# Two-tile rectified blocks, later lower additions, earlier copies, and taps on VectorE in a two-layer mixer and FFN kernel

## The chip, the cores and the metric

The kernel runs on one Trainium2 chip, on 8 cores. Each core computes one of the 8 batch elements, and no data passes between cores. A core has TensorE (PE in the profile), VectorE (DVE), ScalarE (ACT), GpSimd (POOL), SyncE (SP) and 16 DMA engines. DMAs are issued by SP, ACT and POOL, and the profile writes SPq, ACTq and POOLq for the issuing instructions. The metric is the time on the device, in microseconds, of the slowest core.

## The reference, cut to what matters

The input x is 8 x 2048 x 1024. Two layers follow each other. Each has a mixer of four groups of 256 columns and an FFN of width 4096.

```python
for l in range(2):
    h = rms_norm(x, pre_mix_norm[l])
    z = einsum('bsd,de->bse', h, w_in[l])      # split into 13 parts
    y_conv = conv_group(...)   # sigmoid gate, causal depthwise conv of 31 taps, layer_norm, silu
    y_pool = pool_group(...)   # means over the last 2, 4, 8, 16 tokens, minus the token, a small matmul
    y_sgu = sgu_group(...)     # gelu, layer_norm, masked 128x128 mixing over tokens
    y_nsa = nsa_group(...)     # compressed, selected and windowed attention, 4 heads of 64
    mix = concatenate([y_conv, y_pool, y_sgu, y_nsa], axis=-1)
    x = x + rms_norm(einsum('bse,ed->bsd', mix, w_out[l]), post_mix_norm[l])
    h = rms_norm(x, pre_ffn_norm[l])
    f = square(relu(einsum('bsd,df->bsf', h, ffn_w1[l])))
    x = x + rms_norm(einsum('bsf,fd->bsd', f, ffn_w2[l]), post_ffn_norm[l])
```

## The kernel before

**Tiling.** The 2048 tokens of a core are cut into four groups of 512. A unit is one group in one layer, so there are eight: u = 0 to 3 are layer 0, u = 4 to 7 are layer 1, and g = u % 4 is the group. The mixer of unit u runs on every engine beside the FFN of unit v = u - 1, so unit 0's mixer and the FFN of v = 7 run alone, at the start and at the end.

**The order.** Each engine has one instruction stream. It is put together from generators (mixer, FFN, additions, loads), each of which yields a plan position before each piece; `merged()` always takes the piece with the lowest position. `mt(u, name, k)` is the position of a mixer piece, `ft(v, name, k)` that of an FFN piece, and `xh(v, k)` and `xt(v, k)` are the positions of the additions named below. The plans hold fixed costs. Engines wait for each other only through signals (semaphores).

**The mixer of a unit.** First PE transposes the normalised x (`hn`) into `hT` (head, L870) and multiplies it by the input weights in `wm` (L886, L906), with nine blocks called feat. Of these, the gated convolution input goes to `gT` (DVE, L1687), the rotated queries to `qx` (L1694 on DVE, L1273 on ACT). `RG` then gets 32 shifted copies of `gT`, by DMA (L605 on SP, L1264 on ACT in unit 0; 16 for each channel half ch, 8 from each queue), and PE convolves: 64 matmuls for each half, with `wpk` as weights and `RG` as data (L997). `wpk` holds the 31 taps spread over a diagonal: eight instructions `wpk<-taps,lane` (`spread_taps`, L723, on POOL) build it for each layer, in unit 0 for layer 0, in unit 3 for layer 1. Then come compressed attention, the sliding means and the spatial gating, and the score steps.

**Score steps.** Unit g has 32, 64, 80 or 96 of them (`STEPS`). In a step PE multiplies keys and queries, ACT takes the exponential (`PT`, L1341), and three steps later PE multiplies by the values into an accumulator (L1070). The steps go in four parts, (branch, head pair) = (1,0), (1,1), (0,0), (0,1). After each DVE runs `head_out`: reciprocal (L1844), gate (L1846), `RG<-ps,hden` (L1850, which frees the accumulator) and the addition to `oacc` (L1853). PE's next L1070 into that accumulator waits for L1850.

**Beside the scores.** The convolution result is scaled by DVE (L1824, L1828, two parts of 2 + 2), passed through tanh on ACT and finished by DVE (L1838) at steps 8, 13, 20, 24 (`CONV_AT`). Its normalisation `nc_`, and `nx` for the next unit's x, are found by Newton steps on POOL (`POOL_NORM`, L736 to L742), after a first guess by DVE. For the next unit ACT squares x (L1204), DVE guesses and scales x into `hn` (L1533). In unit 0 the squares for unit 1 are taken ahead of the scores (ACT idle then), the guess at `cp` 3, and the scales at steps 3 to 6.

**The FFN.** 32 blocks w1: PE multiplies (L1158) with weights in `ws` (7 slots of 512 KB, loaded by POOL's queue, L829), ACT rectifies into `yb` or, for the first eight blocks, into `r2` (L1420), DVE squares into `fT` (L1937). `r2` is two tiles at the end of `fT`; `yb` is four tiles of their own. Then 64 blocks w2 (L1175). The lower 512 columns of the FFN's result lie in `yb` too, the upper ones in `y2` (part of `fT`), until DVE has multiplied them by norm and gain (L1960) and added them to `xf` (L1962). This takes two instructions for each of 4 tiles and each half: the lower additions (`add` with `dve_xlo`, at `xt`) and the upper ones (`dve_x2`, at `xh`). They run in unit v + 2. Then SP stores `xf`.

**Queues.** SP issues x loads (L590), copies (L605), `bc` (L607) and `gpost`, the `xf` loads and the stores. POOL issues all weights.

## Time and profile before

| what | us |
|---|---|
| median of 3 runs | 1647.61 |
| lowest and highest run | 1646.91, 1649.94 |
| the profiled execution, whole | 1650.99 |
| its span (core 2, the slowest) | 1649.9 |
| spans of the eight cores | 1635.6 to 1649.9 |
| PE busy | 1544.8 (94%) |
| DVE busy | 831.7 (50%) |
| ACT busy | 795.9 (48%) |
| POOL busy | 399.9 (24%) |

All times within the run are us from the start of core 2's span. PE is nearly always busy, so the table is to be read from what is missing: some 105 us in which PE does nothing, and the stretches in which its granted clock is below 1. The shares of the other engines say little, since their work is bunched.

### The profile page before, as it was taken

The numbers are of one execution on the slowest core, as the hardware profiler recorded it, in microseconds if no ns is written. First come the engines' busy times: TensorE is split into PE (matmuls) and PEld (weight loads), VectorE is DVE, ScalarE is ACT, GpSimd is POOL, SyncE is SP. The second block draws the span as 40 slices with busy tenths as digits, with TensorE's granted clock in tenths as the row PEclk, the third lists the DMA queues.
The fourth block names the chain that finished last, engine by engine and source line by source line (L and its number), as shares of the span: only waits on it lengthen the run. The fifth ranks groups of instructions, "written<-read, shape, count | busy, mean of one in ns | idle before, by whom it ended". The sixth has DMA issues, their size and how long they took to land.

```text
span 1649.9 us, 32729 instructions; the slowest of 8 cores (1635.6 to 1649.9 us)
## 1 busy us (share of the span) xinstructions
PE 1544.8 (94%) x10800; PEld 780.6 (47%) x10800; DVE 831.7 (50%) x1737; ACT 795.9 (48%) x1634; POOL 399.9 (24%) x910
## 2 busy tenths in 40 slices
PE   5568999999999998999999999999999999999988
PEld 3344455454555454544444545544455444554433
DVE  5366762458514685145664378244861458413612
ACT  3345364534753556643354345643375444754312
POOL 3333121143101532014221152114220152001210
PEclk9769999999999998999999999999999999999999
DMA  9768869899969998588998999989997888957993
GB/s 163 172 132 169 179 109 213 157 177 181 216 125 181 188 168 227 94 156 161 181 199 200 173 185 207 219 147 162 203 195 156 163 153 157 230 90 159 194 192 93
DMA packets 90548, 281.63 MB, mean 171 GB/s; under 512 B 14320, under 2 KB 21488, under 8 KB 90384
## 3 DMA queue, kind: packets, MB, share of 16 engines
q0 software_dynamic: 58560, 189.70, 70.2%
q1 hardware_dynamic: 30768, 89.53, 15.8%
q8 instruction: 91, 1.49, 0.4%
q14 instruction: 73, 0.60, 0.1%
q10 hardware_dynamic: 1056, 0.31, 0.1%
HBM read 429.24 MB, written 33.55 MB: 280 GB/s over the span
## 4 chain that ended last, share of the span: by engine, by line
PE 77%; DVE 7%; issue 5%; DMA 5%; ACT 4%; POOL 1%; SPq 1%; DVEq 0%; ACTq 0%; POOLq 0%
PE ps L1175 24%; PE ps L1158 20%; PE ps L906 6%; PE ps L1116 6%; PE ps L886 5%; PE ps L1050 4%; PE ps L1070 3%; DMA ws<-ffn_w 3%; PE ps L997 2%; PE ps L1048 2%; DMA RG<-gT 1%; PE ps L870 1%; DVE fT L1937 1%; PE ps L1124 1%; PE ps L1052 1%
## 5 line engine op out<-in xcount | busy, mean ns | idle before, releaser
L1158 PE MATMUL ps<-hT,ws 128*128 128x512 bf16 x2048 | 516.5, 384 | 5.2 <-DMA ws<-ffn_w 4.9
L1175 PE MATMUL ps<-ws,fT 128*128 128x512 bf16 x1984 | 505.3, 379 | 1.3 <-ACT ps L1434 0.8
L829 POOL DMA_DIRECT2D ws<-ffn_w x252 | 137.1, 544 | 868.0 <-PE ps L1175 471.5
L1341 ACT ACTIVATE PT<-ps 128x512 bf16<-128x512 f32 (+3 forms) x544 | 262.2, 493 | 125.1 <-PE ps L1070 103.8
L1158 PEld LDWEIGHTS ps<-hT,ws 128*128 128x128 bf16 x2048 | 176.4, 98 | 180.2 <-issue 21.7
L1175 PEld LDWEIGHTS ps<-ws,fT 128*128 128x128 bf16 x1984 | 173.7, 98 | 154.8 <-issue 3.0
L1420 ACT ACTIVATE yb<-ps 128x512 f32<-128x512 f32 x200 | 119.3, 597 | 189.0 <-PE ps L1158 177.0
L1937 DVE TENSOR_TENSOR fT<-yb 128x512 bf16<-128x512 f32 x200 | 139.4, 709 | 116.7 <-ACT yb L1420 116.1
L1070 PE MATMUL ps<-vaug,PT 128*128 128x65 bf16 x1648 | 139.8, 195 | 14.8 <-DVE RG L1850 14.6
L1070 PEld LDWEIGHTS ps<-vaug,PT 128*128 128x128 bf16 x1648 | 107.8, 99 | 78.4 <-issue 22.4
L906 PE MATMUL ps<-hT,wm 128*128 128x512 bf16 x504 | 117.7, 380 | 5.6 <-DVE qx L1694 4.1
L1050 PE MATMUL ps<-qx,kslc 96*128 96x512 bf16 (+3 forms) x320 | 113.3, 355 | 1.2 <-ACT PT L1341 1.0
L886 PE MATMUL ps<-wm,hT 128*128 128x396 bf16 (+1 forms) x512 | 105.4, 336 | 3.7 <-ACT hT L1218 3.5
L1844 DVE RECIPROCAL hden<-ps 128x8 f32<-128x8 f32 x32 | 6.5, 204 | 176.7 <-PE ps L1070 176.5
L906 PEld LDWEIGHTS ps<-hT,wm 128*128 128x128 bf16 x504 | 48.9, 98 | 65.3 <-issue 7.6
L1048 PE MATMUL ps<-qx,kwin 96*128 96x512 bf16 (+3 forms) x224 | 69.8, 312 | 5.7 <-DVE oacc L1749 3.1
L1508 DVE RECIPROCAL rsm<-stm 128x1 f32<-128x1 f32 x68 | 11.1, 163 | 125.8 <-ACT stm L1188 125.7
L886 PEld LDWEIGHTS ps<-wm,hT 128*128 128x128 bf16 x512 | 49.7, 99 | 49.6 <-issue 9.0
L1420 ACT ACTIVATE fT<-ps 128x512 f32<-128x512 f32 x56 | 33.6, 599 | 78.6 <-PE ps L1158 67.8
L1052 PE MATMUL ps<-tri,identb 128*128 128x128 bf16 x256 | 58.1, 227 | 0.0
L1364 ACT ACTIVATE hT<-ps 128x1024 bf16<-128x1024 f32 x28 | 28.6, 1020 | 58.6 <-PE ps L1116 58.6
L788 POOL DMA_DIRECT2D RG<-gT x112 | 55.1, 501 | 1.9 <-DVE gT L1687 0.9
(279 smaller groups left out, 1980.5 us busy)
## 6 DMA issues: line engine op xcount, KB each, us to landing
ws<-ffn_w POOLq DMA_DIRECT2D x252, 512.0 KB, 9.7
xm<-x SPq DMA_DIRECT2D x32, 512.0 KB, 9.2
x_d<-xm SPq DMA_DIRECT2D x32, 512.0 KB, 7.4
xf<-x_d SPq DMA_DIRECT2D x32, 512.0 KB, 18.8
xm<-x_d SPq DMA_DIRECT2D x32, 512.0 KB, 11.2
wm<-w_feat POOLq DMA_DIRECT2D x28, 512.0 KB, 9.5
wm<-w_out POOLq DMA_DIRECT2D x28, 512.0 KB, 15.8
x_d<-xf SPq DMA_DIRECT2D x16, 512.0 KB, 9.1
```

What stands on the lines that cost most here:

```text
L829: dma(out=ffn_slot(v, k), in_=src).then_inc(*ffn_slot_in(v, k).inc("ffn", v, k))
L886: t = T.matmul(ps[:, b0 + i, 0:wid], lhsT=hT[:, c, i * 128:(i + 1) * 128], rhs=w, start=(c == 0), stop=(c == 7))
L906: t = T.matmul(ps[:, b0 + n % 4, :], lhsT=w, rhs=hT[:, c, :], start=(c == 0), stop=(c == 7))
L1048: t = T.matmul(ps[:, n % 2, 0:ncol], lhsT=kwin[0:96, kt * 128:(kt + 1) * 128], rhs=qx[0:96, h, c0:c0 + ncol], start=True, stop=not (diag o ...
L1050: t = T.matmul(ps[:, n % 2, 0:ncol], lhsT=kslc[0:96, kt * 128:(kt + 1) * 128], rhs=qx[0:96, h, c0:c0 + ncol], start=True, stop=not (diag o ...
L1070: t = T.matmul(ps[:, 2 + h % 2, c0:c0 + 65], lhsT=PT[:, N % NPT, (qt - qlo) * 128:(qt - qlo + 1) * 128], rhs=vaug[:, kt, br, :], start=(fi ...
L1116: t = T.matmul(ps[:, bank, :], lhsT=src[:, cc, i * 128:(i + 1) * 128], rhs=w, start=(c == 0), stop=(c == 7))
L1158: t = T.matmul(ps[:, 4 + n % 4, :], lhsT=w, rhs=hT2[:, c, :], start=(c == 0), stop=(c == 7))
L1175: t = T.matmul(ps[:, 4 + ti, :], lhsT=fT[:, s8 * 4 + c, ti * 128:(ti + 1) * 128], rhs=slot[:, c * 512:(c + 1) * 512], start=(s8 == 0 and c ...
L1341: A.activation(out=PT[:, N % NPT, 0:ncol], in_=ps[:, n % 2, 0:ncol], func=AF.Exp, scale=SCALE).then_inc(*act_p.inc(N))
L1420: A.activation(out=relu_out(v, n), in_=ps[:, 4 + n % 4, :], func=AF.Relu).then_inc(*act_relu.inc(v, n))
L1937: V.tensor_tensor(fT[:, n, :], r, r, op=ALU.mult).then_inc(*dve_f.inc(v, n))
```

## The change

1. **Rectified blocks.** For v >= 1, blocks 0 to 27 (before: 0 to 7) go through the two tiles `r2`; ACT's block n waits for DVE's square n - 2. Blocks 28 to 31 use `yb`, each after the lower addition of the same tile of v - 1. Thus `yb` is free for longer, and the lower additions go from v + 2.055 (the head of unit v + 2) to v + 2.405 (mid-scores). The upper additions are issued first, and their places in units with (v + 2) % 4 == 0 move to .29, .3, .39, .42. The stores to DRAM follow the later of both.
2. **Start of unit 0.** SP issues `bc`, then all 16 copies of channel half 0 and its 8 of half 1, then the x loads of unit 1. ACT issues 8 copies (half 1) in place of 16. The squares of unit 1 move from ACT's stretch before the scores into steps 0 and 1, the guess to step 2, POOL's Newton steps behind it, and the four scales to steps 7 to 10.
3. **Taps.** The eight `wpk<-taps,lane` go from POOL to DVE: in unit 0 four after each `gT` instruction, in unit 3 at steps 66 to 87, every third. The DMAs of `taps` and `lane` come before the late feature weights.
4. **Convolution scaling.** In units with g > 0 it starts at half of the steps (32, 40, 48) in place of step 8; the later pieces follow 5, 12 and 16 steps on. In units 0 and 4 it stays at 8, 13, 20, 24.
5. **Last weights.** The last four w2 weights of v = 7 are loaded into `wpk` and `hn` at steps 30, 42, 54, 66 of unit 7, in place of `wm` at the end of unit 7's mixer.

```diff
-CONV_AT = (8, 13, 20, 24)
...
+def conv_at(u):
+
+    n = len(STEPS[u % NG]) // 2 if u % NG else 8
+    return n, n + 5, n + 12, n + 16
...
-    knots = [(0.0, mt(0, "s", 8)), (q["B1", 0], mt(0, "s", 32)), (q["feat", 4], mt(0, "out", 2)), (q["feat", 5], mt(0, "out", 7, 2)),
...
+    knots = [(0.0, mt(0, "s", 11)), (q["B1", 0], mt(0, "s", 32)), (q["feat", 4], mt(0, "out", 2)), (q["feat", 5], mt(0, "out", 7, 2)),
...
-    return v + 2.055 + (0.011 if v < NU - 2 else 0.025) * k
+    return v + 2.405 + 0.012 * k
...
-    return v + 2 + ((0.28, 0.3, 0.335, 0.35) if (v + 2) % NG == 0 else (0.325, 0.345, 0.37, 0.395))[k]
+    return v + 2 + ((0.29, 0.3, 0.39, 0.42) if (v + 2) % NG == 0 else (0.325, 0.345, 0.37, 0.395))[k]
...
-            return r2[:, n % 2, :] if v and n < 8 else yb[:, n % 4, :]
+            return r2[:, n % 2, :] if v and n < 28 else yb[:, n % 4, :]
...
-            return wm[:, k - 28, :] if v == NU - 1 and k >= 28 else ws[:, (32 * v + k) % NWS, :]
+            if v < NU - 1 or k < 28:
+                return ws[:, (32 * v + k) % NWS, :]
+            spare = wpk[:].rearrange("p g a m -> p (g a m)") if k < 30 else hn[:].rearrange("p i d -> p (i d)")
...
+                        if u == 0 and ch == 0:
+                            dma(out=bc[:].rearrange("p a c -> p (a c)"), in_=P["chan"][0].partition_broadcast(128)).then_inc(*bc_in.inc(0))
...
-                            for b in range(2):
...
+                            for b in range(4 if early_copies(u, ch) else 2):
...
-                        if u == 0 and ch == 0:
-                            dma(out=bc[:].rearrange("p a c -> p (a c)"), in_=P["chan"][0].partition_broadcast(128)).then_inc(*bc_in.inc(0))
-                            for i in range(4):
-                                load_x(1, i, "n1")
+                    if u == 0:
+                        for i in range(4):
+                            load_x(1, i, "n1")
...
-                        yield xh(v, i) + 1e-3
+                        yield max(xh(v, i), xt(v, i)) + 1e-3
...
+                dma(out=lane[:], in_=C["c_lane"]).then_inc(*lane_in.inc())
+                load_taps(0)
...
-                for b in range(8):
-                    spread_taps(0, b)
...
-                    todo.append(("n1", 0, nt(u + 1, N1_GUESS, 2) if u else mt(0, "cp", 3, 4)))
+                    todo.append(("n1", 0, nt(u + 1, N1_GUESS, 2) if u else mt(0, "s", 2, 4)))
...
-                    todo += [("taps", b, mt(u - 1, "s", 8 + 4 * b, 2)) for b in range(8)]
...
+                        q.wait_ge(*dve_taps.at(0, 7))
+                        load_taps(1)
...
-                    yield mt(v, "out", 7, 2) + 0.04 * (k - 28)
-                    q.wait_ge(*pe_out.at(v, 7))
+                    yield mt(v, "s", 30 + 12 * (k - 28), 6)
+                    if k < 30:
+                        q.wait_ge(*pe_conv.at(v, 1))
+                    else:
+                        q.wait_ge(*dve_vtok.at(v, 3))
+                        q.wait_ge(*pe_cmp.at(v, "hid"))
+                        q.wait_ge(*dve_cmp.at(v, "kept"))
...
-                    if u == 0 and n == 2:
-                        first_copies(0)
...
-                        yield mt(0, "hid", 0, 4) if i < 2 else mt(0, "conv", 0, 4)
-                        squares(1, i)
-                    A.activation(out=stf[:, 1:2], in_=epsb[:, 0:1], func=AF.Exp)
...
+                if u == 0:
+                    for i in range(4):
+                        yield mt(0, "s", i // 2, 1 + 2 * (i % 2))
+                        squares(1, i)
...
-                        if v and n < 8:
+                        if v and n < 28:
                             q.wait_ge(*(dve_f.at(v, n - 2) if n > 1 else pe_w2.at(v - 1, 63)))
+                        elif v:
+                            q.wait_ge(*dve_xlo.at(v - 1, n - 28))
                         elif n >= 4:
                             q.wait_ge(*dve_f.at(v, n - 4))
...
-                scale = N1_SCALE if u else (3, 4, 5, 6)
+                scale = N1_SCALE if u else (7, 8, 9, 10)
...
+            def spread_taps(l, b):
+
+                q.wait_ge(*conv_in.at(l))
+                q.wait_ge(*lane_in.at())
+                if l:
+                    q.wait_ge(*pe_conv.at(NG - 1, 1))
+                V.tensor_tensor(wpk[:, b].rearrange("p a (s c) -> p a s c", s=2), taps[:, b].unsqueeze(3).to_broadcast([128, 8, 2, 32]),
+                                lane[:].unsqueeze(1).unsqueeze(1).to_broadcast([128, 8, 2, 32]), op=ALU.mult).then_inc(*dve_taps.inc(l, b))
...
+                    if u == 0:
+                        for b in range(4 * ch, 4 * ch + 4):
+                            spread_taps(0, b)
...
-                    yield mt(0, "cp", 3, 3)
+                    yield mt(0, "s", 2, 3)
...
+                at = conv_at(u)
...
-                    if n in CONV_AT[:2]:
+                    if u == NG - 1 and n >= 66 and n % 3 == 0 and n < 90:
                         yield mt(u, "s", n, 1)
-                        conv_scale(CONV_AT.index(n))
-                    if n == CONV_AT[3]:
+                        spread_taps(1, (n - 66) // 3)
+                    if n in at[:2]:
+                        yield mt(u, "s", n, 1)
+                        conv_scale(at.index(n))
+                    if n == at[3]:
                         yield mt(u, "s", n, 1)
...
+                        if v and n >= 28:
+                            q.wait_ge(*dve_f.at(v, 27))
...
-                            q.wait_ge(*dve_x2.at(v - 1, 3))
+                            q.wait_ge(*dve_xlo.at(v - 1, 3))
...
+                            yield xh(v, ti)
+                            q.wait_ge(*pool_ln.at(v, "f"))
+                            add(ti, y2[:, ti, :], nf[:, 0, ti:ti + 1], 1, dve_x2)
+                        for ti in range(4):
                             yield xt(v, ti)
-                            q.wait_ge(*pool_ln.at(v, "f"))
                             add(ti, yb[:, ti, :], nf[:, 0, ti:ti + 1], 0, dve_xlo)
-                        for ti in range(4):
```

Where the order changes, in three places.

SP's queue from the start of unit 0 to the x loads for unit 1, before:

```order
L590 DMA xm<-x 128x1024 x4
L605 DMA RG<-gT 32x270 x8
L607 DMA bc<-chan 128x1280
L590 DMA xm<-x 128x1024 x4
L605 DMA RG<-gT 32x270 x8
```

and with the change (the copies' line is L622, that of the x loads L605):

```order
L605 DMA xm<-x 128x1024 x4
L618 DMA bc<-chan 128x1280
L622 DMA RG<-gT 32x270 x24
L605 DMA xm<-x 128x1024 x4
L633 DMA gpost<-post 128x1024 x2
```

`bc` and sixteen more copies now stand ahead of the four x loads, which the eight copies of half 1 stood behind.

DVE in the first score steps of unit 0, from the end of compressed attention (`oacc<-ps,cden`) to the second `head_out`, before:

```order
L1522 TENSOR_SCALAR ssm<-ssm 128x4
L1513 TENSOR_SCALAR nx<-ssm 128x4
L1515 TENSOR_SCALAR nx<-nx 128x4
L1552 SCALAR_TENSOR_TENSOR hn<-hn,bns,bc 128x256 x4
L1560 SCALAR_TENSOR_TENSOR vtok<-hn,nv,bc 128x256 x4
L1533 TENSOR_SCALAR hn<-xm,nx 128x1024
L1813 TENSOR_TENSOR uT<-ps,uT 128x512 x2
L1533 TENSOR_SCALAR hn<-xm,nx 128x1024 x3
L1613 COPY gT<-gT 128x4x15
L1824 SCALAR_TENSOR_TENSOR tmpA<-tmpA,bnc,bc 128x256 x2
L1828 SCALAR_TENSOR_TENSOR tmpA<-tmpA,nc_,bc 128x256 x2
L1844 RECIPROCAL hden<-ps 128x8
```

and with the change (L1530 is the guess of `nx`, L1550 the scale into `hn`, L1854 and L1858 the convolution scale, L1874 the reciprocal of `head_out`):

```order
L1539 TENSOR_SCALAR ssm<-ssm 128x4
L1530 TENSOR_SCALAR nx<-ssm 128x4
L1532 TENSOR_SCALAR nx<-nx 128x4
L1843 TENSOR_TENSOR uT<-ps,uT 128x512 x2
L1550 TENSOR_SCALAR hn<-xm,nx 128x1024 x2
L1854 SCALAR_TENSOR_TENSOR tmpA<-tmpA,bnc,bc 128x256 x2
L1858 SCALAR_TENSOR_TENSOR tmpA<-tmpA,nc_,bc 128x256 x2
L1550 TENSOR_SCALAR hn<-xm,nx 128x1024 x2
L1874 RECIPROCAL hden<-ps 128x8
L1876 TENSOR_TENSOR hden<-gsig,hden 128x8
L1880 TENSOR_TENSOR RG<-ps,hden 128x512
```

The guess of `nx` now stands behind the values' normalisation, two scales stand behind the first convolution scale, and all of them stand ahead of the first `head_out`.

DVE in unit 3 ahead of the first `head_out`, before (L1937 squares, L1960 and L1962 add FFN results of v = 1):

```order
L1937 TENSOR_TENSOR fT<-yb 128x512
L1824 SCALAR_TENSOR_TENSOR tmpA<-tmpA,bnc,bc 128x256 x2
L1828 SCALAR_TENSOR_TENSOR tmpA<-tmpA,nc_,bc 128x256 x2
L1937 TENSOR_TENSOR fT<-yb 128x512
L1960 SCALAR_TENSOR_TENSOR fT<-fT,nf,gpost 128x512
L1962 TENSOR_TENSOR xf<-fT,xf 128x512
L1937 TENSOR_TENSOR fT<-yb 128x512
L1844 RECIPROCAL hden<-ps 128x8
L1846 TENSOR_TENSOR hden<-gsig,hden 128x8
L1850 TENSOR_TENSOR RG<-ps,hden 128x512
```

and between the first and the second `head_out` of unit 3 with the change (L1973 squares, L1996 and L1998 add, of `fT` the upper and of `yb` the lower half, L1550 scales x for unit 4):

```order
L1996 SCALAR_TENSOR_TENSOR yb<-yb,nf,gpost 128x512
L1998 TENSOR_TENSOR xf<-yb,xf 128x512
L1973 TENSOR_TENSOR fT<-fT 128x512
L1550 TENSOR_SCALAR hn<-xm,nx 128x1024
L1996 SCALAR_TENSOR_TENSOR yb<-yb,nf,gpost 128x512
L1998 TENSOR_TENSOR xf<-yb,xf 128x512
L1550 TENSOR_SCALAR hn<-xm,nx 128x1024
L1973 TENSOR_TENSOR fT<-fT 128x512
L1996 SCALAR_TENSOR_TENSOR yb<-yb,nf,gpost 128x512
L1998 TENSOR_TENSOR xf<-yb,xf 128x512
L1550 TENSOR_SCALAR hn<-xm,nx 128x1024 x2
L1996 SCALAR_TENSOR_TENSOR yb<-yb,nf,gpost 128x512
```

The convolution scaling has gone from ahead of the first `head_out`, and the lower additions have come in between the scales ahead of the second.

## Rows read from the trace of the kernel before

**Rows 1.** The page: busy time by engine, and one group of its costliest instructions.

```profile
PE 1544.8 (94%) x10800; PEld 780.6 (47%) x10800; DVE 831.7 (50%) x1737; ACT 795.9 (48%) x1634; POOL 399.9 (24%) x910
...
L1937 DVE TENSOR_TENSOR fT<-yb 128x512 bf16<-128x512 f32 x200 | 139.4, 709 | 116.7 <-ACT yb L1420 116.1
```

**Rows 2.** PE's waits over the whole run: waiting line, releaser, us in total, times, longest.

```profile
PE ps L1070 <- DVE RG L1850: 14.6, 11, 4.2
...
PE ps L1014 <- DVE tmpA L1781: 6.3, 3, 3.5
PE ps L1158 <- DMA ws<-ffn_w: 4.9, 7, 1.1
```

**Rows 3.** SP and PE timelines at the start: start, us, instructions, idle before.

```profile
50.85 5.10 SPq L605 DMA_DIRECT2D RG<-gT  x8
...
72.17 3.57 PE L997 MATMUL ps<-wpk,RG 128*128 128x64 bf16 x64 [10.38 <-DMA RG<-gT]
```

**Rows 4.** The chain that ended last, in unit 0: start, us, what.

```profile
55.36 16.37 DMA RG<-gT
...
103.26 0.85 PE ps L870 x8
```

**Rows 5.** Instructions that read gT: the landing times of all its copies.

```profile
DMA to landing us min/median/max: 2.2/4.9/16.4
```

**Rows 6.** POOL's timeline at the start.

```profile
43.35 8.04 POOL L723 TENSOR_TENSOR wpk<-taps,lane 128x512 bf16<-128x512 bf16 x8 [23.36 <-DMA taps<-conv_pk]
```

**Rows 7.** DVE's timeline in unit 0.

```profile
99.75 2.07 DVE L1533 TENSOR_SCALAR hn<-xm,nx 128x1024 bf16<-128x1024 f32 x3
...
103.40 0.88 DVE L1824 SCALAR_TENSOR_TENSOR tmpA<-tmpA,bnc,bc 128x256 f32<-128x256 f32 x2 [1.45 <-POOL nc_ L742]
...
105.95 0.69 DVE L1850 TENSOR_TENSOR RG<-ps,hden 128x512 f32<-128x512 f32 x1
```

**Rows 8.** ACT and POOL timelines: a square of unit 1's x, the first Newton step of nx.

```profile
62.55 1.06 ACT L1204 ACTIVATE fT<-xm 128x1024 bf16<-128x1024 f32 x1
...
93.21 0.34 POOL L736 TENSOR_TENSOR nx<-nx 128x4 f32<-128x4 f32 x1 [6.66 <-DVE nx L1515]
```

**Rows 9.** Core 2 by stretches: length, busy (instructions) of PE, PEld, DVE, ACT, POOL, clock, DMA.

```profile
62.00:92.00 30.00, 10.00 (x154) 7.66 (x155) 12.30 (x38) 9.65 (x18) 6.14 (x8) 0.65 0.70 126
92.00:125.00 33.00, 27.14 (x227) 17.44 (x228) 21.44 (x54) 16.27 (x36) 9.01 (x28) 0.65 0.61 140
600.00:625.00 25.00, 20.35 (x162) 10.47 (x160) 20.37 (x29) 16.84 (x38) 11.86 (x24) 0.97 0.85 162
625.00:650.00 25.00, 22.21 (x152) 11.18 (x153) 15.93 (x22) 13.44 (x27) 10.63 (x20) 0.82 0.84 227
1425.00:1450.00 25.00, 24.31 (x218) 12.95 (x217) 5.00 (x9) 18.42 (x35) 2.00 (x4) 1.00 0.85 217
1550.00:1575.00 25.00, 22.00 (x100) 9.11 (x99) 10.02 (x15) 7.16 (x12) 3.27 (x7) 1.00 1.04 249
```

**Rows 10.** Unit 3, DVE's timeline.

```profile
611.05 3.05 DVE L1937 TENSOR_TENSOR fT<-yb 128x512 bf16<-128x512 f32 x1 [0.73 <-ACT yb L1420]
...
621.63 0.74 DVE L1960 SCALAR_TENSOR_TENSOR fT<-fT,nf,gpost 128x512 f32<-128x512 f32 x1
```

**Rows 11.** Unit 3, POOL and PE timelines.

```profile
611.48 2.07 POOL L723 TENSOR_TENSOR wpk<-taps,lane 128x512 bf16<-128x512 bf16 x2
...
625.10 0.21 PE L1070 MATMUL ps<-vaug,PT 128*128 128x65 bf16 x1 [4.22 <-DVE RG L1850]
...
643.61 0.28 PE L1070 MATMUL ps<-vaug,PT 128*128 128x65 bf16 x4 [2.67 <-DVE RG L1850]
```

**Rows 12.** Unit 4, PE's timeline.

```profile
776.07 2.44 PE L906 MATMUL ps<-hT,wm 128*128 128x512 bf16 x8 [2.19 <-DVE qx L1694]
...
833.78 0.38 PE L1014 MATMUL ps<-mixedT,poolw 128*128 128x512 bf16 x1 [3.51 <-DVE tmpA L1781]
```

**Rows 13.** The chain that ended last, in the last FFN: start, us, what.

```profile
1560.38 25.97 DMA ws<-ffn_w
```

37 lines of the change are left out of this document (17 added, 20 removed).

## The prediction, made before the changed kernel was run

> **What bounds the kernel now.** I read the busy times first, then PE's waits, then the stretches in which PE idles or its clock is low, and last the timelines around each long wait. PE is busy 1544.8 of 1649.9 us, DVE half of the time and POOL a quarter [rows 1]. So PE sets the time, and a change can win only what stands in its 105 us of idle time, or in low clock. The reader is to see in the waits that few of these us have one cause: 14.6 us in eleven waits for a `head_out`, 6.3 in three for DVE's convolution input, 4.9 in seven for FFN weights [rows 2], and one wait of 10.38 us for the shifted copies in unit 0 [rows 3]. The stretch table shows where the clock was low: 0.65 from 62 to 125 us, 0.82 from 625 to 650 [rows 9]. The change touches four of these places.
>
> **Start of unit 0, up to the scores.** The last copy was issued by SP at 55.36 and took 16.37 us to land [rows 4]; half of the copies took 4.9 or less [rows 5]. It stood behind four x loads of 512 KB, and SP's eight last copies began only at 50.85 [rows 3]. Now SP issues 24 copies in a row. A copy costs 5.10/8 = 0.64 us of its queue [rows 3], and SP's row began 8.9 us before 50.85, at 41.9, when `gT` of half 0 was there. 24 x 0.64 = 15.3, so the last goes out at 57.2, with no x load in front of it, and lands at 62.1 by the median. PE was free at 72.17 - 10.38 = 61.8 [rows 3], so the wait shrinks to about 0.5: -9.9. ACT sends only eight copies where it sent sixteen, which lets its evacuations go earlier. The taps on DVE are not seen in the trace. One bound is 0.69, a DVE instruction on a tile of the same 128x512, with fp32 input [rows 7]; the other is POOL's 8.04/8 = 1.0 [rows 6]. Small 16-bit operands speak for the lower side; I take 0.6, and from 0.4 to 1.0 for the range. Eight put the copy to `qx`, which follows them, 4.8 us later, while PE has two or three feats to do and at its end waits for `hid` anyway: nought, up to +3 at 1.0 each. PE ran the convolution at a clock that the stretch gives as 0.65 [rows 9]; its half took 3.57 us [rows 3]. Without the idle time ahead some of that comes back: 0 to -2.7, I take -2. The scores of unit 0 then begin 11.9 us earlier.
>
> **Start of unit 0, the scores.** Here most of it is given back. The squares cost 1.05 each [rows 8], and ran while PE waited. Now four of them stand between the exponentials: 4 x 1.05 + 3 x 0.55 for the exponentials between, less the 0.5 by which the guess stood behind compressed attention, moves `nx` by 5.3 us. On POOL two Newton chains run after each other, from 93.21 [rows 8] to 103.40, when DVE's first convolution scale, which waited 1.45 us for `nc_`, began [rows 7]. By the new order DVE does this scale (2 x 0.88), then two scales into `hn` at 0.69 each (2.07/3 [rows 7]), and only then `head_out`, 1.1 us up to the end of L1850. So `head_out` ends at 103.4 + 5.3 + 1.8 + 1.4 + 1.1 = 113.0, against 105.95 + 0.69 = 106.6 [rows 7]: +6.4 measured from the start of the scores. Before, PE also did unit 1's 32 transposes ahead of this wait, 4 x 0.85 = 3.4 us [rows 4]; they now come after it, because `hn` is later. That is 9.8 given back of 11.9: **-2.1** for the start. It is -9 if `nc_` is ahead of `nx` on POOL or the squares slip into gaps, and +3 if the last copy lands as late as before.
>
> **Unit 3.** PE waited 4.22 us for L1850 at 625.10 [rows 11]. Ahead of it DVE is busy 20.4 of 25 us [rows 9] with two convolution scales (3.6), additions and squares. POOL's taps ran there: during two of them (2.07 us from 611.48 [rows 11]) a square that usually takes 0.71 [rows 1] took 3.05 [rows 10], a loss of 2.3. Both causes go, 5.9 us of DVE's work for a wait of 4.2, so the wait goes whole. What is late next is the second `head_out`. Four lower additions, 4 x (0.74 + 0.69) = 5.7 us [rows 10], now stand ahead of it, where PE waited 2.67 us before, at 643.61 [rows 11]; the contention and half of the squares leave. I take +2.7 there, from 0 to +5.7. The clock of 0.82 over 25 us [rows 9] is a loss of up to 4.5 us, which followed on the wait; with a new idle stretch of 5 us near it, I take back 1.5. Unit 3: -4.2 + 2.7 - 1.5 = **-3.0**. The taps at steps 66 to 87 lie beside almost no DVE work, and are hidden.
>
> The Trainium skill, in SBUF — State Buffer, "SBUF: two separate sides", says that whichever of VectorE (with two SBUF inputs) and GpSimd starts first holds the shared port pair for the whole instruction. The square started at 611.05, 0.43 us ahead of POOL [rows 10, 11], and by that rule it would have ended undisturbed and moving the taps would give DVE nothing; the row shows the square stretched by the whole of POOL's 2.07 us. By the rule only the 3.6 us of scaling would leave, the first wait would keep 0.6 us, and the sum would be -18.0 in place of -18.6.
>
> **Unit 4.** PE waited 2.19 us for `qx` at 776.07, and 3.51 for DVE's convolution input at 833.78 [rows 12]. In both stretches DVE had upper and lower additions in its queue. The lower ones leave both: 5.7 us [rows 10], so both waits go, -5.7. Some clock behind the first comes back, 0 to -3, I take -1.3. In return the additions fall in mid-scores, where DVE in unit 4, which has only 32 steps, keeps its convolution scaling at step 8: +1.5, from 0 to +4. Unit 4: **-5.5**.
>
> **Units 1, 2, 5, 6, 7.** Of the eleven waits for L1850, 14.6 us [rows 2], 4.2 is unit 3's first and 2.7 its second [rows 11]. The other 7.7 are spread over nine; with the scaling at half of the steps, no conv scale stands ahead of a first `head_out` in units 2, 3, 6, 7. I take **-3.0**, from -6 to +2, as the lower additions come nearer to the second. The r2 coupling costs nothing where DVE is at most one block late: DVE waited 116.1 us for ACT in front of its squares [rows 1], so nearly always it is DVE that waits.
>
> **The end.** PE waits in the last FFN for weights, 4.9 us in seven waits [rows 2]. The load behind one of them took 25.97 us to land [rows 13], since the DMA engines have a share of 1.04, and PE is busy 22.0 of 25 [rows 9]. Four loads of 512 KB leave this stretch and go to unit 7, where the share is 0.85 from 1425 to 1450 [rows 9]. At that stretch's 249 GB/s [rows 9] a load is 2.1 us of all engines, so 8.4 us of transfers leave a queue that is less than 5 us late: **-5.0**, from -3 to -5.5. In unit 7 they lie beside a little stretch with room; no cost.
>
> **The sum** is -2.1 - 3.0 - 5.5 - 3.0 - 5.0 = -18.6 us against the profiled execution's 1651.0, which makes 1632.4. The median of the runs is 3.4 us lower, at 1647.6, and the same steps lead from it to **1629**.
>
> **Rivals.** (a) Slower: the lower additions end on PE's path. Four of them are 5.7 us of DVE [rows 10] between two `head_out`s, in six units: 34 us if DVE has no idle time there, which gives 1647.6 - 18.6 + 34 = 1663. It decides against the change from about 19 of these 34 us on, that is where DVE has less than 2.5 us idle in such a stretch, on average. For it speaks unit 3 [rows 9]; against it that DVE is busy only half of the time. (b) The start gives nothing, or costs: a late copy (16.37 again) or a longer chain of squares makes it +3 in place of -2: 1634. (c) The last weights are not what limits: the transfers of `xf` fill the end, and the loads in unit 7 get in the way of unit 7's own: +5: 1634. (d) The second wait of unit 3 takes the whole of the first, and the clock stays low: +4 to +6: 1634. (e) Better: the start keeps 7 us more and the clock of units 3 and 4 comes back whole: 1615 to 1622.
>
> **How the numbers follow.** The forecast, 1623 to 1635, has 0.45. One or two of (b), (c) and (d) together, 1635 to 1644, have 0.24. (e) has 0.11. Half of (a), an end within 0.2% of the time before (1644.3 to 1650.9), has 0.07; all of it, slower, 0.13. The difference of 0.2% is about what a measurement of this kernel can tell from none. Faster is then 0.80. The range is 1614 to 1650: it leaves out the slower cases, and leaves little below.
>
> **What would show it.** The wait in front of L997 is under 2 us, and the scores of unit 0 begin 10 to 13 us earlier; then a new wait of 6 to 10 us stands before unit 0's first `head_out`. In unit 3 the first wait is gone and the second is 3 to 7 us. The waits at `qx` and at the convolution input in unit 4 are gone. The last FFN has no wait for `ws` over 0.3 us. A DVE tap of over 1 us, ACT idle for squares in mid-FFN, or waits of over 3 us in front of several second `head_out`s would show the prediction wrong.

## The result, and the profile after

| | median of eight executions, us | ratio to before (95% interval) | profiled span, us |
|---|---|---|---|
| before | 1650.8 | | 1649.9 |
| changed | 1658.35 | 1.0044 (1.0027 to 1.0061) | 1656.5 |

Two executions of the changed kernel, of 1861.61 and 1833.82 us, ran in a slower state of the chip, in which the cores of one die show a lower clock; the ratios here and below are of the other executions alone. The change makes the kernel slower by 0.44%, some 7 us. The forecast was 1629, and faster.

The page of the changed kernel, its busy time:

```profile
PE 1547.7 (93%) x10800; PEld 782.3 (47%) x10800; DVE 835.0 (50%) x1753; ACT 795.0 (48%) x1634; POOL 389.8 (24%) x894
```

PE has the same work as before (1544.8 us [rows 1]) in a span that is 6.6 us longer. Where it waits, over the whole run of core 2 (L1085 was L1070, L1012 was L997, L1029 was L1014, L1190 was L1175, L921 was L906, L1065 is a score matmul):

```profile
PE ps L1085 <- DVE RG L1880: 28.0, 14, 7.5
...
PE ps L1012 <- DMA RG<-gT: 6.3, 1, 6.3
...
PE ps L1065 <- ACT PT L1358: 4.0, 4, 2.4
PE ps L1029 <- DVE tmpA L1811: 3.7, 3, 2.1
PE ps L921 <- DMA wm<-w_feat: 3.5, 2, 2.5
...
PE ps L1190 <- DMA ws<-ffn_w: 1.5, 1, 1.5
```

[rows 2] has the waits for `ws` at the first kind of block (L1158); before the change there was one more at L1175:

```profile
PE ps L1175 <- DMA ws<-ffn_w: 0.6, 1, 0.6
```

The reader is to see two things. The waits for the weights of the last FFN are down from 5.5 (4.9 and 0.6) to 1.5 us, and those for the convolution input from 6.3 to 3.7. But the waits for a `head_out`, which the change was most about, have nearly doubled: 28.0 us in 14 places, against 14.6 in 11.

**The start.** SP's queue, VectorE's stream, and PE at the end of it (start, us, instruction, idle before):

```profile
38.64 15.68 SPq L622 DMA_DIRECT2D RG<-gT  x24
54.41 2.42 SPq L605 DMA_DIRECT2D xm<-x  x4
...
42.84 2.70 DVE L1569 TENSOR_TENSOR wpk<-taps,lane 128x512 bf16<-128x512 bf16 x4
...
87.85 0.17 DVE L1539 TENSOR_SCALAR ssm<-ssm 128x4 f32<-128x4 f32 x1 [1.33 <-ACT fT L1219]
...
97.69 0.88 DVE L1854 SCALAR_TENSOR_TENSOR tmpA<-tmpA,bnc,bc 128x256 f32<-128x256 f32 x2 [3.29 <-POOL nc_ L754]
...
99.47 1.41 DVE L1550 TENSOR_SCALAR hn<-xm,nx 128x1024 bf16<-128x1024 f32 x2
...
101.38 0.69 DVE L1880 TENSOR_TENSOR RG<-ps,hden 128x512 f32<-128x512 f32 x1
...
86.78 0.48 PE L1063 MATMUL ps<-qx,kwin 96*128 96x384 bf16 x1 [1.97 <-ACT PT L1358]
...
102.21 0.38 PE L1085 MATMUL ps<-vaug,PT 128*128 128x65 bf16 x4 [7.55 <-DVE RG L1880]
...
111.86 0.48 PE L1065 MATMUL ps<-qx,kslc 96*128 96x384 bf16 x1 [2.39 <-ACT PT L1358]
```

The four taps take 2.70 us, 0.68 each. The x loads go out at 54.41, behind 24 copies of 0.65 us in one row. The guess of `nx` waits 1.33 us for a square of ACT (L1219) and comes at 87.85; the convolution scale waits 3.29 us for `nc_`, two scales follow, and L1880 is done at 102.1. PE has waited 7.55 us for it, and after it waits 2.39 us for ACT's exponentials.

The copy wait on different cores, before and after (PE's timeline of cores 4 and 5 before, then of cores 4 and 2 after):

```profile
60.55 2.04 PE L997 MATMUL ps<-wpk,RG 128*128 128x64 bf16 x64
```

```profile
70.97 3.57 PE L997 MATMUL ps<-wpk,RG 128*128 128x64 bf16 x64 [11.03 <-DMA RG<-gT]
```

```profile
64.25 3.46 PE L1012 MATMUL ps<-wpk,RG 128*128 128x64 bf16 x64 [6.33 <-DMA RG<-gT]
```

```profile
63.75 3.41 PE L1012 MATMUL ps<-wpk,RG 128*128 128x64 bf16 x64 [6.30 <-DMA RG<-gT]
```

This is what one profile page could not show. The prediction's 10.38 us [rows 3] was the wait of the slowest core. Cores 5 and 6 were like it (11.03 and 10.20); the other five waited 0 to 4.65, and core 4 not at all. After, all eight wait 4.2 to 6.3 us.

PE also came to this wait at another time. These are its waits in the input products of unit 0: before, with the change (two rows), and in the run further down that has the new order of copies alone (L918 there is L906):

```profile
51.12 8.25 PE L906 MATMUL ps<-hT,fT 128*128 128x512 bf16 x24 [3.29 <-ACT qx L1273]
```

```profile
43.38 0.61 PE L937 MATMUL ps<-identb,PT 128*64 128x128 bf16 x8 [1.35 <-DVE gT L1713]
...
46.29 8.75 PE L921 MATMUL ps<-hT,fT 128*128 128x512 bf16 x32 [2.31 <-DVE qx L1724]
```

```profile
45.90 5.34 PE L918 MATMUL ps<-hT,fT 128*128 128x512 bf16 x24 [0.28 <-ACT qx L1283]
```

Before, PE waited 3.29 us for a copy that ACT made only after eleven of its sixteen DMA issues. With eight issues on ACT 0.28 is left. With the taps on VectorE, PE waits instead for `gT` and `qx`, whose instructions stand around the taps in VectorE's stream: 1.35 + 2.31 = 3.7 us. It is so on all eight cores of every run that has unit 0's taps on VectorE (1.34 to 1.38, and 2.3 to 2.7), and on no core of the others. What the shorter queue of ACT gave, the taps of unit 0 took.

**Units 3 and 4.** PE's waits for the first two `head_out`s of unit 3, VectorE ahead of the second, and its taps:

```profile
622.62 0.19 PE L1085 MATMUL ps<-vaug,PT 128*128 128x65 bf16 x1 [0.85 <-DVE RG L1880]
...
641.06 0.38 PE L1085 MATMUL ps<-vaug,PT 128*128 128x65 bf16 x4 [5.34 <-DVE RG L1880]
...
634.73 0.75 DVE L1996 SCALAR_TENSOR_TENSOR yb<-yb,nf,gpost 128x512 f32<-128x512 f32 x1
635.58 0.69 DVE L1998 TENSOR_TENSOR xf<-yb,xf 128x512 f32<-128x512 f32 x1
636.19 1.41 DVE L1550 TENSOR_SCALAR hn<-xm,nx 128x1024 bf16<-128x1024 f32 x2
637.51 0.75 DVE L1996 SCALAR_TENSOR_TENSOR yb<-yb,nf,gpost 128x512 f32<-128x512 f32 x1
638.37 0.69 DVE L1998 TENSOR_TENSOR xf<-yb,xf 128x512 f32<-128x512 f32 x1
...
669.43 4.30 DVE L1569 TENSOR_TENSOR wpk<-taps,lane 128x512 bf16<-128x512 bf16 x7
```

The first wait has shrunk from 4.22 [rows 11] to 0.85, the second has grown from 2.67 to 5.34. Between the `yb` additions stand the scales, as the order said. In unit 4:

```profile
759.84 2.72 PE L921 MATMUL ps<-hT,wm 128*128 128x512 bf16 x6 [2.47 <-DMA wm<-w_feat]
...
830.99 0.38 PE L1029 MATMUL ps<-mixedT,poolw 128*128 128x512 bf16 x1 [0.95 <-DVE tmpA L1811]
...
853.05 0.38 PE L1085 MATMUL ps<-vaug,PT 128*128 128x65 bf16 x4 [3.46 <-DVE RG L1880]
```

The wait for `qx` [rows 12] went, and one of 2.47 us for a weight DMA has come just ahead of its place (the longest such wait there is 0.2 to 1.4 us on the other cores). The one at the convolution input fell from 3.51 to 0.95, and a new one of 3.46 stands at the first `head_out`. Ahead of that `head_out`, from 841.62 us on, VectorE runs the eight instructions of the four `yb` additions and then the convolution scale:

```profile
846.60 0.74 DVE L1996 SCALAR_TENSOR_TENSOR yb<-yb,nf,gpost 128x512 f32<-128x512 f32 x1
...
849.26 0.87 DVE L1854 SCALAR_TENSOR_TENSOR tmpA<-tmpA,bnc,bc 128x256 f32<-128x256 f32 x2
...
852.22 0.69 DVE L1880 TENSOR_TENSOR RG<-ps,hden 128x512 f32<-128x512 f32 x1
```

The stretches, with columns as in [rows 9]:

```profile
625.00:650.00 25.00, 19.66 (x149) 9.95 (x147) 13.95 (x26) 13.81 (x27) 5.20 (x15) 0.86 0.59 146
850.00:875.00 25.00, 21.95 (x145) 11.34 (x146) 13.13 (x29) 10.75 (x24) 4.67 (x17) 0.86 0.90 199
1550.00:1575.00 25.00, 25.00 (x117) 11.33 (x116) 14.91 (x23) 8.87 (x15) 3.71 (x7) 1.00 1.04 162
```

The clock is 0.86 around the second wait of unit 3, where it was 0.82 [rows 9], and 0.86 around the new one of unit 4: means between the two levels, 1.2 and 2.4 GHz. The last FFN is full (25.0 of 25, where it was 22.0 [rows 9]).

**Where the time went, core by core.** The same instruction can be found in both traces, so each place has a difference. This table is the changed kernel's start time minus the time before, at the `gT` of unit 1, at the last `head_out` of units 3, 4, 5, 7, and at the end:

```
core    u1 gT   u3 h    u4 h    u5 h    u7 h    end
0        +8.2    +6.0    +4.1    +5.7    +6.5    +0.1
2        -0.6    -1.1    +3.1    +8.7   +12.8    +6.6
4       +14.7   +14.3   +13.1   +17.2   +21.4   +17.8
7       +13.8   +13.9   +12.1   +16.8   +20.9   +16.6
median  +10.7    +9.1    +7.6   +12.8   +17.1   +10.4
```

Core 2, which the prediction read, gains 0.6 us at the start. The median core loses 10.7. Up to the end of unit 4 the median core gets 3 us back; in units 5 to 7 it loses 9.5, and the last FFN gives 6.7. A single core's column at the start also holds luck: where the late copies fall changes from one execution to the next (see the run with the last weights alone). Inside the scores of a unit the differences are nearly the same on all cores.

### The profile page after: what moved, and what is told of

It is laid out like the page before. It is cut to its first block, busy times and chain, and to the rows that moved or that the text cites. A ratio compares the mean times of both kernels' runs of the same rounds, so it can differ in the third digit from the quotient of the medians.

```text
span 1656.5 us, 32730 instructions; the slowest of 8 cores (1646.6 to 1656.5 us)
## 1 busy us (share of the span) xinstructions
PE 1547.7 (93%) x10800; PEld 782.3 (47%) x10800; DVE 835.0 (50%) x1753; ACT 795.0 (48%) x1634; POOL 389.8 (24%) x894
## 4 chain that ended last, share of the span: by engine, by line
PE 77%; DVE 8%; issue 5%; DMA 4%; ACT 4%; POOL 1%; SPq 1%; DVEq 0%; ACTq 0%; POOLq 0%
PE ps L1173 23%; PE ps L1190 23%; PE ps L921 6%; PE ps L1131 6%; PE ps L901 4%; PE ps L1065 4%; PE ps L1085 3%; DMA wm<-w_feat 2%; PE ps L1012 2%; PE ps L1063 2%; DMA ws<-ffn_w 1%; DVE fT L1973 1%; PE ps L885 1%; SPq L622 1%; PE ps L1067 1%
## 5 line engine op out<-in xcount | busy, mean ns | idle before, releaser
L1190 PE MATMUL ps<-ws,fT 128*128 128x512 bf16 x1984 | 504.0, 379 | 2.3 <-DMA ws<-ffn_w 1.5
L1190 PEld LDWEIGHTS ps<-ws,fT 128*128 128x128 bf16 x1984 | 174.3, 98 | 158.3 <-issue 4.2
L1437 ACT ACTIVATE fT<-ps 128x512 f32<-128x512 f32 x196 | 117.2, 598 | 216.6 <-PE ps L1173 179.5
L1973 DVE TENSOR_TENSOR fT<-fT 128x512 bf16<-128x512 f32 x196 | 135.2, 701 | 122.9 <-ACT fT L1437 122.3
L1085 PE MATMUL ps<-vaug,PT 128*128 128x65 bf16 x1648 | 140.8, 196 | 28.0 <-DVE RG L1880 28.0
L1085 PEld LDWEIGHTS ps<-vaug,PT 128*128 128x128 bf16 x1648 | 108.6, 100 | 92.1 <-issue 37.2
L921 PE MATMUL ps<-hT,wm 128*128 128x512 bf16 x504 | 118.8, 383 | 6.8 <-DMA wm<-w_feat 3.5
L1065 PE MATMUL ps<-qx,kslc 96*128 96x512 bf16 (+3 forms) x320 | 113.2, 354 | 4.3 <-ACT PT L1358 4.0
L921 PEld LDWEIGHTS ps<-hT,wm 128*128 128x128 bf16 x504 | 49.0, 98 | 68.1 <-issue 11.6
L1525 DVE RECIPROCAL rsm<-stm 128x1 f32<-128x1 f32 x68 | 11.1, 163 | 123.8 <-ACT stm L1203 123.7
L1973 DVE TENSOR_TENSOR fT<-yb 128x512 bf16<-128x512 f32 x60 | 42.1, 706 | 52.8 <-ACT yb L1437 52.7
L1874 DVE RECIPROCAL hden<-ps 128x8 f32<-128x8 f32 x32 | 6.5, 205 | 120.3 <-PE ps L1085 120.3
L1437 ACT ACTIVATE yb<-ps 128x512 f32<-128x512 f32 x60 | 35.7, 597 | 41.9 <-PE ps L1173 35.3
## 6 DMA issues: line engine op xcount, KB each, us to landing
wm<-w_feat POOLq DMA_DIRECT2D x28, 512.0 KB, 12.1
```

The source lines that it names most:

```text
L921: t = T.matmul(ps[:, b0 + n % 4, :], lhsT=w, rhs=hT[:, c, :], start=(c == 0), stop=(c == 7))
L1065: t = T.matmul(ps[:, n % 2, 0:ncol], lhsT=kslc[0:96, kt * 128:(kt + 1) * 128], rhs=qx[0:96, h, c0:c0 + ncol], start=True, stop=not (diag o ...
L1085: t = T.matmul(ps[:, 2 + h % 2, c0:c0 + 65], lhsT=PT[:, N % NPT, (qt - qlo) * 128:(qt - qlo + 1) * 128], rhs=vaug[:, kt, br, :], start=(fi ...
L1190: t = T.matmul(ps[:, 4 + ti, :], lhsT=fT[:, s8 * 4 + c, ti * 128:(ti + 1) * 128], rhs=slot[:, c * 512:(c + 1) * 512], start=(s8 == 0 and c ...
L1437: A.activation(out=relu_out(v, n), in_=ps[:, 4 + n % 4, :], func=AF.Relu).then_inc(*act_relu.inc(v, n))
L1973: V.tensor_tensor(fT[:, n, :], r, r, op=ALU.mult).then_inc(*dve_f.inc(v, n))
```

## The experiments

Fourteen kernels ran. Start times are compared core by core at the same instruction of the profiled executions, and the median of the eight differences is given. Ratios are to the kernel before, measured beside it on the same chip. The first four runs, the next four, the next four and the last two had a chip each, so a difference between two groups carries both intervals, some 4 us.

Two theories to begin with. A: the start is the loss. B: the two-tile blocks and the additions are the loss, in the units behind it.

**Squares, guess and scales back** (changed kernel, one part undone):

```diff
-                        yield mt(0, "s", i // 2, 1 + 2 * (i % 2))
+                        yield mt(0, "hid", 0, 4) if i < 2 else mt(0, "conv", 0, 4)
-                scale = N1_SCALE if u else (7, 8, 9, 10)
+                scale = N1_SCALE if u else (3, 4, 5, 6)
-                    yield mt(0, "s", 2, 3)
+                    yield mt(0, "cp", 3, 3)
```

> The changed kernel with one part undone: the squares of unit 1's x, the guess, the Newton steps and the scales of unit 0 stand again where they stood before. Theory A (the start is the loss: four squares between the first exponentials push both Newton chains, and with them the first head_out of unit 0, by 7.5 us on every core): the wait of 7.5 us for L1880 in unit 0 falls to about 1 us, the transposes are again done ahead of it, and the time falls by 8 to 11 us from the changed kernel's 1.0044, to a ratio of 0.998 to 0.9995 against before. Theory B (the two-tile blocks and the lower additions are the loss, spread over units 4 to 7): the ratio stays at 1.003 to 1.006.

0.9972 (0.9961 to 0.9984): 12 us faster than the changed kernel, by 0.72% of the time. At unit 1's `gT` the cores stand at -1.9 us against before, where the changed kernel stood at +10.7. Theory A holds, but the gain goes beyond its 8 to 11 us.

**The whole start back** (copies, `bc` and x loads as before too; taps still on VectorE):

```diff
-                            for b in range(4 if early_copies(u, ch) else 2):
+                            for b in range(2):
+                        if u == 0 and ch == 0:
+                            ...
+                            for i in range(4):
+                                load_x(1, i, "n1")
```

> The changed kernel with the whole start of unit 0 as before (copies half by SP and half by ACT, x loads between them, squares ahead of the scores); the taps stay on VectorE. Theory A: as with the squares back, the long wait for the first head_out goes; cores whose last copy lands late (3 of 8 in the profile before, 10 to 11 us of wait) are late again, so the slowest core is at about 0.998 to 1.001 of before. If the new order of copies is worth something by itself, this run is 3 to 9 us slower than the one with the squares alone back. Theory B: 1.003 to 1.006.

1.0014 (0.9997 to 1.0032). It is 7 us slower than with the squares alone back, so the new order of the copies is worth something by itself here. All eight cores wait 11.1 to 14.9 us for the last copy here, not three.

**Copies alone** (kernel before, with the new order of copies):

```diff
+                            for b in range(4 if early_copies(u, ch) else 2):
-                            for i in range(4):
-                                load_x(1, i, "n1")
+                    if u == 0:
+                        for i in range(4):
+                            load_x(1, i, "n1")
```

> The kernel before with one part of the change: SP issues bc and 24 copies ahead of the x loads, ACT 8 copies. Theory A: the waits of 10 to 11 us of three cores in front of the convolution of unit 0 fall to 4 to 6 us, the other cores, which waited 0 to 4.7 us, gain nothing or lose up to 4; the squares then wait for later x loads, which costs up to 4 us. The slowest core falls by 2 to 6 us, a ratio of 0.996 to 0.999. Theory B says nothing of this part. If the copies cost as much as they gain, the ratio is 1.000 and all cores are within 3 us of each other at the start of the scores.

0.9956 (0.9939 to 0.9974), 7 us faster and a little beyond what was expected. At unit 1 the three cores with the late copy gain 10.5 to 15.7 us, the others lie between -3.6 and +5.9. The waits for copies are 3.2 to 6.3 us on all.

**Blocks and additions back** (changed kernel, with part 1 undone):

```diff
-            return r2[:, n % 2, :] if v and n < 28 else yb[:, n % 4, :]
+            return r2[:, n % 2, :] if v and n < 8 else yb[:, n % 4, :]
-    return v + 2.405 + 0.012 * k
+    return v + 2.055 + (0.011 if v < NU - 2 else 0.025) * k
```

> The changed kernel with one part undone: blocks 8 to 27 through yb again, the lower additions in the head of the unit. Theory A: the start's loss of about 10 us stays, so the ratio is 1.002 to 1.008, and in unit 4 the wait of 2.2 us for qx comes back while the one of 3.5 us for head_out goes. Theory B: the time falls by 7 us or more, to a ratio of 1.000 or below.

0.9927 (0.9910 to 0.9943): 19 us faster than the changed kernel. So theory B holds too, and theory A is not the whole: there are two losses, and this is the larger.

**Tiles only** (the two tiles stay, additions, their order and the stores as before):

```diff
-    return v + 2.405 + 0.012 * k
+    return v + 2.055 + (0.011 if v < NU - 2 else 0.025) * k
-                            yield xh(v, ti)
-                            add(ti, y2[:, ti, :], nf[:, 0, ti:ti + 1], 1, dve_x2)
                         for ti in range(4):
                             yield xt(v, ti)
                             add(ti, yb[:, ti, :], nf[:, 0, ti:ti + 1], 0, dve_xlo)
+                        for ti in range(4):
+                            yield xh(v, ti)
+                            add(ti, y2[:, ti, :], nf[:, 0, ti:ti + 1], 1, dve_x2)
```

> The changed kernel with the additions where they stood before (positions, order and stores), but with the two tiles for blocks 8 to 27. With everything of this part undone the ratio was 0.9927, against 1.0044 with it: 19 us. Theory C (the two tiles are the loss: ACT is held by DVE's square two blocks back, and the exponentials queue behind it): the ratio stays between 1.001 and 1.006. Theory D (the additions in mid-scores, on DVE's way to the second head_out, are the loss): the ratio falls to 0.992 to 0.995, the second head_out of unit 3 waits 0 to 1 us in place of 5.3, and the clock there is at 1.

0.9933 (0.9910 to 0.9956), within the intervals the same as with the whole part undone; place by place behind unit 1's `gT` the two differ by 0.9 us at most, either way. The tiles cost nothing that shows; the additions are the loss (theory D). PE's waits in unit 3 without them (PE's timeline, core 5, the slowest):

```profile
622.54 0.19 PE L1085 MATMUL ps<-vaug,PT 128*128 128x65 bf16 x1 [0.85 <-DVE RG L1880]
...
635.79 0.28 PE L1085 MATMUL ps<-vaug,PT 128*128 128x65 bf16 x4 [0.16 <-DVE RG L1880]
```

0.16 us stand there in place of 5.34, and the clock from 625 to 650 us is 1.00. By the median of each core's own difference, from place to place, the changed kernel loses against this one: between the first two `head_out`s 2.1 us in unit 2, 5.2 in unit 3, 1.5 in unit 4, 0.8 in unit 5, 2.1 in unit 6, 2.2 in unit 7; 2.1 more up to the last `head_out` of unit 3, 1.5 ahead of the first one of unit 5, and 1.7 in the last FFN. It wins 2.6 ahead of the first one of unit 4. At the end it is +18.4 by the median.

**Four parts.** The kernel before with copies, taps, convolution scaling and last weights:

```diff
+                            for b in range(4 if early_copies(u, ch) else 2):
...
+                            spread_taps(0, b)
...
+    n = len(STEPS[u % NG]) // 2 if u % NG else 8
...
+                    yield mt(v, "s", 30 + 12 * (k - 28), 6)
```

> The kernel before with four of the changed kernel's parts: the new order of copies, taps on VectorE, convolution scaling at half of the steps, last weights into spare tiles; squares, scales, blocks and additions as before. If the losses of squares and additions are separate, they add up: 1.0044 - 0.0072 - 0.0117 = 0.9855, some 1626 us. If they overlap (one hides the other), 0.990 to 0.993.

0.9879 (0.9854 to 0.9904). It lies between the two forecasts: the sum, 0.9855, is just inside the interval, and the ratio alone can't exclude an overlap of a few us. The traces speak for two separate losses. Behind unit 1's `gT` this kernel and the one with blocks and additions back, which has the late squares, guess and scales, differ by 1.2 us at most at any place and by 1.3 in all; between the first scores and that `gT` they differ by 9.6 us.

**Without the taps on VectorE:**

```diff
-                        for b in range(4 * ch, 4 * ch + 4):
-                            spread_taps(0, b)
+                    todo += [("taps", b, mt(u - 1, "s", 8 + 4 * b, 2)) for b in range(8)]
```

> The same four parts without the taps on VectorE: they stay on POOL, in unit 3 too, and their DMA late. Taps are worth something if in unit 3 VectorE's squares are stretched again and the waits of the first two head_outs come back in part: 2 to 5 us slower than with taps on VectorE. If the start gains from taps on POOL (unit 0's feats undisturbed, last copy landed earlier, as in the run with the copies alone), the two cancel: within 0.15%.

0.9916 (0.9888 to 0.9943), 6 us slower. Both effects show at once in the trace: 2.2 us earlier at unit 1's `gT` (from 9.1 earlier to 3.4 later on the single cores), then 5.2 later between the first two `head_out`s of unit 3 on every core, where PE waits 5.4 us again. The first wait of unit 3 is 1.2 us here, where it was 4.22 [rows 11]: moving the scaling is enough for it too, with the taps still on POOL. The copies land in 2.3 to 3.1 us by the median of each core, where they took 6.6 to 7.1 with the taps on VectorE and their DMA early.

**Without the last weights** (the four loads into `wm` at the end of unit 7's mixer):

```diff
-                    yield mt(v, "s", 30 + 12 * (k - 28), 6)
+                    yield mt(v, "out", 7, 2) + 0.04 * (k - 28)
+                    q.wait_ge(*pe_out.at(v, 7))
```

> The same four parts without the last weights: the four loads go into wm at the end of unit 7's mixer again. If these loads were what made the last FFN wait for weights, its waits of 5 us come back and the run is 3 to 6 us slower than with them, on every core. If not, within 1 us.

0.9924 (0.9903 to 0.9945), 7 us slower, a little more than expected; 7.1 us of it lie behind the last `head_out`. Its waits for `ws`, on its slowest core:

```profile
PE ps L1164 <- DMA ws<-ffn_w: 6.7, 5, 2.1
```

**Taps split** (unit 0's on POOL and their DMA late, unit 3's on VectorE):

```diff
+                for b in range(8):
+                    G_.tensor_tensor(wpk[:, b].rearrange(...), ...).then_inc(*pool_taps.inc(0, b))
-                        for b in range(4 * ch, 4 * ch + 4):
-                            spread_taps(0, b)
```

> The four parts (0.9879), with unit 0's taps and their DMA back on POOL where they were before, and only unit 3's taps on VectorE. In the stretches of the two runs before, taps on POOL made the start 2.4 us shorter and unit 3 5.2 us longer. If these are two separate effects, this run is 2 to 3 us faster than the four parts: a ratio of 0.985 to 0.987. If the start's difference was scatter of the landing times, it is equal to the four parts within 1 us.

0.9848 (0.9821 to 0.9874), 5 us faster than the four parts, though the two intervals overlap. 3.6 us of it is there at unit 1's `gT`, as much as the two waits for `gT` and `qx` shown above, which are gone on every core. The start still has a long wait. On the slowest core, the squares' group (what their engine waited for), and PE's wait for the masked exponentials:

```profile
L1225 ACT ACTIVATE fT<-xm x4: 1057/1057/1057, 62.2 to 73.9; 128x1024 bf16<-128x1024 f32 x4
...
  DMA xm<-x: 15.0, 4
...
PE ps L1001 <- POOL PT L825: 12.3, 11, 8.7
```

The x loads go out behind the copies, so ACT's squares wait for them, and the exponentials stand behind the squares.

**Guess late** (the four parts, squares ahead of the scores, but guess and scales as in the changed kernel):

```diff
-                    yield mt(0, "cp", 3, 3)
+                    yield mt(0, "s", 2, 3)
-                scale = N1_SCALE if u else (3, 4, 5, 6)
+                scale = N1_SCALE if u else (7, 8, 9, 10)
```

> The four parts, with the squares of unit 1 ahead of the scores, but the guess at step 2, POOL's Newton steps behind it and the scales at steps 7 to 10 as in the changed kernel. Theory A1 (ACT's squares between the exponentials are the cause of the 7.5 us wait): the wait for the first head_out of unit 0 is 0 to 2 us and the ratio stays at 0.987 to 0.989. Theory A2 (the later guess and the scales on VectorE ahead of head_out are the cause): the wait is 4 us or more, and the time is 5 us or more above the four parts, 0.991 to 0.994.

0.9915 (0.9896 to 0.9933), 6 us slower than the four parts, with intervals that touch. PE's wait for the first `head_out` of unit 0 is there without any square in the scores (PE's timeline, core 2):

```profile
102.31 0.38 PE L1085 MATMUL ps<-vaug,PT 128*128 128x65 bf16 x4 [7.33 <-DVE RG L1876]
```

It is 6.9 to 7.3 us on every core where the trace names what ended it. The wait comes from the guess and the scales (theory A2). From the first score to unit 1's `gT` this kernel takes 7.2 us more than the four parts. The changed kernel takes 9.6 us more over the same stretch than the one with squares, guess and scales back. So the squares' place between the exponentials is left with some 2.4 us, about the 1.97 that PE waits for an exponential at 86.78 in the changed kernel and not here. The ratios would give it some 6 of the 12 us, but across two chips and with what the first copies do from run to run. No run moved it alone against the changed kernel.

**Taps alone** (kernel before, taps on VectorE in both units):

```diff
+                        for b in range(4 * ch, 4 * ch + 4):
+                            spread_taps(0, b)
+                        spread_taps(1, (n - 66) // 3)
```

> The kernel before with the taps on VectorE alone, in both units, and their DMA early. In the run with the whole start back, all eight cores waited 11 to 15 us for the last copy, against three of eight before. If the taps on VectorE (half 1 of gT later, so that copies meet the x loads) cause this, all eight cores wait 10 us or more here too, and the slowest core is 0 to 4 us slower than before, less some 3 us won in unit 3: a ratio of 0.999 to 1.002. If it was scatter, three or four cores wait so long, and the ratio is 0.997 to 0.999.

0.9968 (0.9953 to 0.9984), 5 us faster than before and faster than expected. The start is 10.0 us later at unit 1 (median), and all eight cores wait 12.1 to 14.7 us for the last copy. Unit 3 gives 9.4 us of it back (from its `gT` to the last `head_out`), and the cores that were slowest had their late copy before already. A square of VectorE in unit 3, ahead of the same convolution scale as in [rows 10], on core 2:

```profile
609.45 0.69 DVE L1958 TENSOR_TENSOR fT<-yb 128x512 bf16<-128x512 f32 x1 [0.73 <-ACT yb L1424]
```

It took 3.05 us beside POOL's taps [rows 10].

**Last weights alone:**

```diff
+                    yield mt(v, "s", 30 + 12 * (k - 28), 6)
+            spare = wpk[:].rearrange("p g a m -> p (g a m)") if k < 30 else hn[:].rearrange("p i d -> p (i d)")
```

> The kernel before with the last four weights of v = 7 loaded into spare tiles in unit 7. The waits for ws in the last FFN, 4.9 us on core 2, go on every core: 4 to 6 us faster, a ratio of 0.9965 to 0.9975.

0.9960 (0.9940 to 0.9980), 6.6 us, a little more than expected. Behind the last `head_out` the median core is 7.1 us faster, and 0 to 1.1 us of waits for `ws` are left, where 4.7 to 6.8 stood before.

Up to unit 7 this kernel is the one before. So its profile shows the start a second time, on cores 1 and 2:

```profile
72.07 3.57 PE L1016 MATMUL ps<-wpk,RG 128*128 128x64 bf16 x64 [12.78 <-DMA RG<-gT]
```

```profile
58.32 2.04 PE L1016 MATMUL ps<-wpk,RG 128*128 128x64 bf16 x64
```

Now cores 1 and 6 wait for a late copy (12.78 and 9.93 us), and core 2, which waited 10.38 in the profile before, does not wait at all. Which cores are late is a matter of the execution. In the nine comparable executions of the kernel before that were measured beside the last two runs, the slowest core was core 0, 2, 4, 5 or 6.

**Squares between** (taps split, and ACT's squares of unit 1's x moved behind the compressed exponentials):

```diff
                     A.activation(out=PT[0:nk, h, :], ...).then_inc(*act_pc.inc(u, h))
+                if u == 0:
+                    for i in range(4):
+                        squares(1, i)
```

> The run with the taps split (0.9848), with one move: ACT does the compressed exponentials first and the four squares of unit 1's x behind them, ahead of the evacuation of the means; guess and scales stay early. In the run with the taps split the squares waited 15.0 us in all for x loads on the slowest core, and PE 3 to 12 us for the exponentials behind them. Theory E (the late x loads hold ACT, and with it PE, and that is where the early copies' gain goes): PE's wait for the masked exponentials falls to 1.3 us on every core, the means or the first scores wait for part of it, and the time falls by 2 to 6 us, to 0.981 to 0.984. Theory F (the x loads are needed as much by the guess and the scales ahead of the scores): the wait moves to the mixedT evacuation whole, and the time stays within 1 us.

0.9846 (0.9820 to 0.9871), the same as before this move; the miss is theory E's size. PE's wait for the masked exponentials, on core 5:

```profile
PE ps L1001 <- POOL PT L825: 6.5, 11, 1.3
```

It fell from 12.3 to 6.5 us in the run (the longest from 8.7 to 1.3), and the median core is 1.5 us earlier at unit 1. At the end nothing is left of it. Where it went was not tried.

**Convolution scaling back** (taps split, scaling at 8, 13, 20, 24 in all units):

```diff
-    n = len(STEPS[u % NG]) // 2 if u % NG else 8
+    n = 8
```

> The run with the taps split, with the convolution's scaling at steps 8, 13, 20, 24 again in every unit. The traces so far lay the loss of 1 to 3 us between the copies and the scores' second part of unit 5, and the gain of 1.9 us at the second head_out of units 2 and 6, on this part. If the scaling's place is worth what was forecast, the first head_out of units 2, 3, 6, 7 waits 0.9, 2 to 4, 0.9 and 2 us again, and the run is 3 to 7 us slower than the taps split (0.987 to 0.989). If most of unit 3's gain was the taps', it is within 2 us (0.984 to 0.986), and unit 5's loss goes.

0.9895 (0.9870 to 0.9920), 7.7 us slower by the ratio, with intervals that touch, and by the median of the profiled cores only 2.6. Place by place the scaling's move wins 0.7, 0.3, 0.4 and 0.7 us in units 2, 3, 6 and 7 and loses 0.4 in unit 5. So it is a gain, but its size stays open between 2 and 8 us. In unit 3 the waits are small without it (PE's timeline, core 5):

```profile
611.26 0.19 PE L1091 MATMUL ps<-vaug,PT 128*128 128x65 bf16 x1 [0.85 <-DVE RG L1878]
...
625.67 0.28 PE L1091 MATMUL ps<-vaug,PT 128*128 128x65 bf16 x4 [1.04 <-DVE RG L1878]
```

So unit 3's first wait of 4.22 us goes with POOL's taps alone, as it also went with the scaling alone; the second one and the lost clock go only with the taps.

**What the best version is.** The kernel with copies, last weights and scaling as in the change, taps on VectorE in unit 3 only, and squares, guess, scales, blocks and additions of before: 0.9848, with the squares behind the exponentials 0.9846 and a median of 1621.95 us. It beats both kernels.

## Why the prediction was wrong

Two steps failed. The larger is the cost of the lower additions in mid-scores: the sum charges +2.7 in unit 3 and +1.5 in unit 4 for them, nothing in the other units, and books 5.7 us of gain in unit 4 for their leaving the head. The runs show part 1 to cost 19 us in all, and 18 of it with the tiles left in place. The other is the start, booked as -2.1 from one core's waits, while the median core is 10.7 us later at unit 1. From the runs, the parts are worth about +19 (blocks and additions), +12 (squares, guess and scales), -7 (copies), -7 (last weights), -5 (taps) and -2 to -8 (scaling). This makes +4 to +10, against the +7 measured, though the parts were taken from two different kernels.

**The first wait of the start (-9.9): of the right kind, but taken from one core of one execution.** On that core the convolution began 8.4 us earlier, at 63.75 (the working says 62.3), and the scores 9.3 us earlier, not 11.9. The copies landed in 7.1 us by the median, not 4.9, and the convolution took 3.41 us where 3.57 was, so the 2 us of clock did not come back. The wait itself is 6.30 and not 0.5, since PE came to it 4.3 us earlier than before and the last copy landed 1.5 us later than forecast. The copies alone do make the slowest core 7 us faster. But five of eight cores had no late copy to win, in the next execution it is other cores, and the costs of the rest of the change fall on all eight. Core 4 went from 1635.6 to 1653.5. The step that failed is that the saving of one core was set against costs that every core pays.

**The giving back (+9.8): near in size, wrong in its cause.** From the start of the scores to unit 1 core 2 lost 8.7 us, and a new wait of 7.55 stands at the first `head_out`. But the prediction put the 5.3 us of delay of `nx` on the squares. The run with the guess late has nearly the same wait (7.33) and 7.2 us of the loss with the squares out of the way; the squares are left with some 2.4. That the size came out is in part luck.

**Taps (0.6 us each): right in length, wrong in cost.** They took 0.68 in unit 0, 4.30/7 = 0.61 in unit 3. The sum takes nought for their place in unit 0, "up to +3 at 1.0 each". At 0.68 they already make PE wait 1.35 us for `gT` and 2.31 for `qx`, on every core, and without them the start is 3.6 us shorter. Besides, all eight cores had the late copy in two runs that kept the old order of copies, and the copies took longer to land. For this the taps were moved together with their DMA, so which of the two does it stays open.

**Unit 3 (-3.0): near,** -1.8 on core 2 from `gT` to the last `head_out`. The first wait went (0.85 left), the second came to 5.34 as priced (2.67 + 2.7). But the wait of 2.67 that it was added to was itself mostly the taps' (1.1 us is left with the taps moved alone), and without the additions the second wait is 0.16. The taps alone give 9.4 us in this unit, about the same as with the scaling moved too, and the additions spent 7.3 of it again.

**Unit 4 (-5.5): wrong.** Core 2 lost 4.2 us. The additions took the waits at `qx` and the convolution input away, but a weight DMA was next at 2.47 us, and the additions made a new wait of 3.46 at the first `head_out` with the clock at 0.86. The median core gained 1.5. At the first `head_out`, +1.5 had been taken for the additions, from 0 to +4.

**Units 5 to 7 (part of -3.0): wrong, and the largest.** They lost 9.7 us on core 2. Of the median core's 9.5 the additions make 7.4, against the tiles-only run; the other 2 are in that run too, 0.8 of them by the scaling in unit 5, and the rest stays open. It is rival (a), additions between two `head_out`s, which was priced at 34 us in six units; the whole of it was given 0.13 and half of it 0.07. Over all units the additions came to 18, near the 19 that the prediction named as the point where they decide; 13.9 of the 18 stand between first and second `head_out`s, as rival (a) says. The evidence against it, that DVE is busy half of the time, was the average that hides the place: the additions were moved into the one part of a unit in which the scales, the squares and `head_out` already stand in a row. The bound of 5.7 us for a unit was nearly reached in the one with least room (5.2 us in unit 3); the others lost 0.8 to 2.2 there.

**The coupling of the tiles (0): right.** The tiles-only run is equal to the run with all undone, within the intervals.

**The end (-5.0): right in kind, larger in size:** 6.2 us on core 2, 7 and 6.6 us in the two runs that isolate it. One wait for `ws` of 1.5 us is left, where none over 0.3 was expected.

**The weighed rule.** In unit 3 of the run with the taps alone, the scaling is still at step 8, and the first `head_out` comes 3.3 us earlier than before, counted from `gT` (median of the cores). Its squares take 0.69 us there and none is stretched. So VectorE did lose that time to POOL's taps. The rule of the Trainium skill (SBUF — State Buffer, "SBUF: two separate sides"), by which the square that started first would have run undisturbed, is not borne out there: by the starts in the profile the square came 0.43 us ahead of POOL [rows 10, 11] and was still the one that took 3.05 us.

## What to carry to other kernels

Before a saving is booked, read the same wait on every core, and in a second execution if there is one: a wait that some cores have can be won only down to the next core, while an added chain is paid by all. When work is moved to an engine's "idle" part, look at what stands there between the two events that the bound engine waits for, not at its mean share. And when one part of a change improves a place, undo each other part against it, since a gain can hide a loss in the very same wait. A wait that was there before need not be the floor to which a new cost is added: here it was of another cause, which the same change took away.

## What the hardware showed that was not expected

Copies of 32 x 270 elements landed in 2.1 to 4.0 us by each core's median in the five kernels with the new order of copies in which POOL does unit 0's taps and their DMA comes late. In the seven with the same order of copies in which VectorE does them and their DMA comes early, it was 5.4 to 7.5 us. The start's late copy (about 10 us or more of wait) hit three of eight cores of the kernel before in one execution and two of eight, one of them another core, in a second, and eight of eight in both kernels with the old copies and the new taps. And TensorE's granted clock in the stretch from 75 to 100 us was 0.50 to 0.54 on all cores of the changed kernel, which is nearly all of it at the lower level, 1.2 GHz, against 0.59 to 0.64 before; PE was busy 10.2 to 11.8 of these 25 us, against 12.4 to 15.7.
